# A hybrid decoder layer on eight cores: feed-forward weights cast at their first use, transfers in halves, and the setup in another order

### What does this kernel compute?

```
h = layer_norm(x, ln_in_g, ln_in_b)
z = h @ w_in                                # 1024 -> 1536
y_s5  = s5_mixer(z[..., :512], ...)         # 32 groups, 64-dim complex diagonal state, GELU, GLU
y_lru = rglru_mixer(z[..., 512:1024], z[..., 1024:], ...)   # conv of width 4, gated recurrence
h = layer_norm(ALPHA*h + concat(rms_norm(y_s5), rms_norm(y_lru)) @ w_mix_out, ...)
h = layer_norm(ALPHA*h + cross_attention(h, layer_norm(mem), w_q, w_k, w_v, w_o), ...)
h = layer_norm(ALPHA*h + square(relu(h @ w_ff1)) @ w_ff2, ...)   # 1024 -> 4096 -> 1024
```

### What does the change do?

1. **Feed-forward cast at first use.** `pool_ff` and its semaphores go. The 16 feed-forward tiles become "cast" tiles like all others: cast by POOL into the ring for chunk 0, kept by SP, read in bf16 from chunk 1 on.
2. **Transfers in halves.** `xt`, the residual `R` and the output are moved in two transfers of 1 MB, each with a semaphore of its own. The first half of `xt` is loaded five f steps earlier, once `xc` is free; the first half of the output goes two z steps earlier, after four of the eight scaled tiles.
3. **The setup in another order.** ACT writes the zeros (copies of a broadcast `zero`), POOL none. POOL starts the first four weight casts only when both halves of the first `xt` have landed. On DVE the powers are split from the lag products; the powers, which feed ACT's first steps, stay ahead of the norm of chunk 0, the lag products, tables and `csl` products come behind it. PE transposes `Gall` behind the projection of chunk 0 (step 13, not 3), and ACT's steps move accordingly.

```
     def pe_program():
-            if step == 3:
+            if step == 13:
                 pe_setup_in()
...
     def dve_program():
             if step == 2:
+                dve_setup_powers()
+            elif step == 7:
                 dve_setup_lags()
-            elif step == 7:
+                dve_setup_tables()
                 dve_setup_out()
-                dve_setup_tables()
...
     def act_program():
+        ACT.wait_ge(S["consts"], 1)
+        act_zero(Gall[:].rearrange("p r q h t c -> p (r q h t c)"), 8192)
...
         for step in prologue(act_f):
-            if step == 3:
-                act_setup_lags()
+            if step == 2:
+                act_zero(W4F[:].rearrange("p q h r s -> p (q h r s)"), 8192)
+            elif step == 3:
+                act_setup_powers()
             elif step == 7:
+                ACT.wait_ge(S["su_cn"], 1)
+                ACT.activation(cn, cn, AF.Ln).then_inc(S["su_act"], 1)
+            elif step == 9:
+                act_setup_lags(0)
+            elif step == 11:
+                act_setup_lags(1)
+            elif step == 13:
                 for q in range(16):
...
+                act_zero(W4K[:].rearrange("p q i s -> p (q i s)"), 6144)
-            elif step == 13:
+            elif step == 14:
                 act_setup_out()
...
+    def act_zero(out, n):
+        ACT.activation(out, zero[:].to_broadcast([128, n]), AF.Copy).then_inc(S["su_z"], 1)
...
     def pool_top_up():
-        pool_ff()
...
     def pool_program():
-        POOL.memset(Gall[:], 0.0).then_inc(S["su_z"], 1)
         POOL.wait_ge(S["d_bsl"], 16)
         POOL.wait_ge(S["d_csl"], 16)
+        POOL.wait_ge(S["d_xt0"], 16)
+        POOL.wait_ge(S["d_xt1"], 16)
         for n in range(4):
             first(n)
...
-        POOL.memset(W4F[:], 0.0).then_inc(S["su_z"], 1)
-        POOL.memset(W4K[:], 0.0).then_inc(S["su_z"], 1)
...
+    def sp_input(n, h):
+        SP.dma_start(out=xt[:, 4 * h:4 * h + 4, :], in_=xT_v[:, 4 * h:4 * h + 4, n * NT:(n + 1) * NT]).then_inc(S[f"d_xt{h}"], 16)
...
     def sp_f(n):
-        for _ in range(42):
+        for _ in range(37):
+            yield
+        if n + 1 < NCH:
+            SP.wait_ge(S["l_g1"], 4 * (n + 1))
+            sp_input(n + 1, 0)
+        for _ in range(5):
             yield
         if n + 1 < NCH:
             SP.wait_ge(S["r_out"], 4 * (n + 1))
-            SP.dma_start(out=xt[:], in_=xT_v[:, :, (n + 1) * NT:(n + 2) * NT]).then_inc(S["d_xt"], 16)
+            sp_input(n + 1, 1)
...
     def sp_x(n):
-        if n >= 2:
-            SP.wait_ge(S[f"d_out{n % 2}"], 16 * (n // 2))
-        SP.dma_start(out=R[n % 2][:].rearrange("p a b -> p (a b)"), in_=sc_z[n % 2]).then_inc(S[f"d_zl{n % 2}"], 16)
+        for h in range(2):
+            if n >= 2:
+                SP.wait_ge(S[f"d_out{h}"], 16 * (n - 1))
+            SP.dma_start(out=R[n % 2][:, 4 * h:4 * h + 4, :].rearrange("p a b -> p (a b)"),
+                         in_=sc_z[n % 2][:, 2048 * h:2048 * h + 2048]).then_inc(S[f"d_zl{h}"], 16)
...
+    def sp_out(n, h):
+        SP.wait_ge(S["y_aff"], 8 * n + 4 * h + 4)
...
     def sp_z(n):
-        for _ in range(4):
-            yield
-        SP.wait_ge(S["y_aff"], 8 * (n + 1))
-        SP.dma_start(out=outT_v[:, :, n * NT:(n + 1) * NT], in_=R[n % 2][:]).then_inc(S[f"d_out{n % 2}"], 16)
+        yield
+        yield
+        sp_out(n, 0)
+        yield
+        yield
+        sp_out(n, 1)
         yield
```

More of the change, by code:

```diff
@@ L248, in build_program @@
     sl = ar.new("sl", [128, 3, 16], F32)
+    zero = ar.new("zero", [128, 1], F32)
     SM = ar.new("SM", [128, 26, 16], F32)
@@ L318, in build_program @@
     kept = {}
-    ff_tiles = [(name, k) for name in ("ff1a", "ff2a", "ff1b", "ff2b") for k in range(4)]
     landed = []
@@ L329, in landing @@
         landed.append((S[which], 16 * loads[which]))
[L331 to L335, removed]
     def ring_take(name, k, sem, value):
@@ L342, in ring_take @@
             tiles.append((W32[name][k], "cast", None, (S[sem], value)))
-        elif name.startswith("ff"):
-            tiles.append((WBF[name][k], "ff", ff_tiles.index((name, k)), (S[sem], value)))
         elif (name, k) in kept:
@@ L682, in dve_program @@
         DVE.memset(ones_rms[:], 1.0 / 512.0)
-        DVE.engine_nop().then_inc(S["consts"], 1)
+        DVE.memset(zero[:], 0.0).then_inc(S["consts"], 1)
         DVE.memset(XL[:, :, 0:4], 0.0).then_inc(S["l_head"], 1)
@@ L753, in over_channels, with dve_setup_powers @@
         return v.unsqueeze(3).to_broadcast([128, 16, 8, 16])
-    def dve_setup_lags():
+    def dve_setup_powers():
         a_re, a_im = sl[:, 0, :], sl[:, 1, :]
@@ L795, in dve_setup_lags @@
              pr, pi_, yr, yi, ta, tb)
+        DVE.wait_ge(S["d_vecs"], 16)
+        DVE.tensor_scalar(out=halves[:, 0, :], in0=vecs[:, VC["b_a"]:VC["b_a"] + 4], scalar1=0.5, scalar2=None, op0=ALU.mult)
+        DVE.tensor_scalar(out=halves[:, 1, :], in0=vecs[:, VC["b_x"]:VC["b_x"] + 4], scalar1=0.5, scalar2=None, op0=ALU.mult)
+        DVE.tensor_scalar(out=halves[:, 2, :], in0=vecs[:, VC["b_glu"]:VC["b_glu"] + 4], scalar1=0.5, scalar2=None,
+                          op0=ALU.mult).then_inc(S["consts"], 1)
+        DVE.wait_ge(S["su_act"], 6)
+        DVE.tensor_scalar(out=halves[:, 3, :], in0=halves[:, 3, :], scalar1=1.0, scalar2=None, op0=ALU.add).then_inc(S["su_cn"], 1)
+    def dve_setup_lags():
         DVE.wait_ge(S["d_bsl"], 16)
@@ L805, in dve_setup_lags @@
         DVE.tensor_tensor(out=T3[:], in0=T3[:], in1=T2[:], op=ALU.add).then_inc(S["su_g"], 1)
[L806 to L812, removed]
     def dve_setup_out():
@@ L817, in dve_setup_out @@
         ts(csl[:, 1], csl[:, 1], -1.0, ALU.mult)
-        DVE.wait_ge(S["su_act"], 7)
+        DVE.wait_ge(S["su_act"], 15)
         DVE.tensor_scalar(out=halves[:, 3, :], in0=halves[:, 3, :], scalar1=-4.0, scalar2=None, op0=ALU.mult).then_inc(S["su_cn"], 1)
@@ L821, in dve_setup_out @@
         xr, xi = over_channels(LA[:, 0]), over_channels(LA[:, 1])
-        DVE.wait_ge(S["su_act"], 15)
-        DVE.wait_ge(S["su_g"], 3)
+        DVE.wait_ge(S["su_act"], 14)
         DVE.wait_ge(S["su_G"], 2)
@@ L834, in dve_setup_tables @@
     def dve_setup_tables():
-        DVE.wait_ge(S["su_g"], 5)
+        DVE.wait_ge(S["su_g"], 3)
         tt(COS[:, :, 0], LP[:, 0, :, 0], at["irho"], ALU.mult)
@@ L973, in dve_f @@
     def dve_f(n):
-        DVE.wait_ge(S["d_xt"], 16 * (n + 1))
+        DVE.wait_ge(S["d_xt0"], 16 * (n + 1))
         if n:
@@ L979, in dve_f @@
         yield
+        DVE.wait_ge(S["d_xt1"], 16 * (n + 1))
         DVE.tensor_tensor(out=n_xb[:, 2:4], in0=xt[:, 4:8:2, :], in1=xt[:, 5:8:2, :], op=ALU.add).then_inc(S["n_xb"], 1)
@@ L1200, in act_program, with act_setup_powers @@
         periods(act_f, act_x, act_y, act_z, lambda: None)
-    def act_setup_lags():
+    def act_zero(out, n):
+        ACT.activation(out, zero[:].to_broadcast([128, n]), AF.Copy).then_inc(S["su_z"], 1)
+    def act_setup_powers():
         ACT.wait_ge(S["su_g"], 1)
@@ L1207, in act_setup_lags @@
                 ACT.activation(LA[:, :, :, 4 * h + tl], LP[:, :, :, 7 - 2 * tl - h], AF.Copy).then_inc(S["su_act"], 1)
+    def act_setup_lags(ri):
         ACT.wait_ge(S["su_z"], 1)
[L1209 to L1214, removed]
+        ACT.wait_ge(S["su_g"], ri + 2)
+        for g in range(2):
+            rows = slice(64 * g, 64 * g + 64)
+            ACT.activation(Gall[rows, ri].rearrange("p q h t c -> p (q h t) c")[:, :, 16 * g:16 * g + 16],
+                           (T1, T3)[ri][rows].rearrange("p q t c -> p (q t) c"), AF.Copy).then_inc(S["su_G"], 1)
     def act_setup_out():
@@ L1309, in act_f @@
     def act_f(n):
-        ACT.wait_ge(S["d_xt"], 16 * (n + 1))
         if n:
@@ L1315, in act_f @@
         for h in range(2):
+            ACT.wait_ge(S[f"d_xt{h}"], 16 * (n + 1))
             ACT.activation(n_sq[:, 4 * h:4 * h + 4, :], xt[:, 4 * h:4 * h + 4, :], AF.Square).then_inc(S["n_sq"], 1)
@@ L1514, in pool_top_up @@
             fills["pool"] += 1
[L1516 to L1524, removed]
     def pool_program():
@@ L1571, in pool_affine @@
                 POOL.wait_ge(S[before], m0 + kt + 1)
+            elif kt % 4 == 0:
+                POOL.wait_ge(S[f"d_zl{kt // 4}"], 16 * (n + 1))
             POOL.tensor_scalar(out=r[:, kt, :], in0=r[:, kt, :], scalar1=vc(gname, kt), scalar2=vc(bname, kt),
@@ L1575, in pool_x @@
     def pool_x(n):
-        POOL.wait_ge(S[f"d_zl{n % 2}"], 16 * (n // 2 + 1))
         pool_affine(n, None, 0, "ln_in_g", "ln_in_b", "h0")
@@ L1606, in sp_top_up @@
             if kind != "cast":
[L1607 to L1611, removed]
+                if kind not in ("b", "c") and kind not in seen:
                     SP.wait_ge(S[f"keep{kind % 4}"], 16 * kept_before[kind + 1][kind % 4])
@@ L1630, in sp_program @@
         SP.dma_start(out=csl[:], in_=csl_d).then_inc(S["d_csl"], 16)
-        SP.dma_start(out=xt[:], in_=xT_v[:, :, 0:NT]).then_inc(S["d_xt"], 16)
```

(20 more changed lines are left out.)

2 lines of the change are left out of this document (removed).

### What does the profiler show before the change?

One profiled execution on the slowest core, in us unless ns is written; L12 is line 12 of the kernel. 1 busy time (PEld: TensorE's weight loads), 2 busy tenths in 40 slices (PEclk: granted clock), 3 DMA queues, 4 the chain that ended last, 5 costly groups with the idle time before them and its releaser, 6 DMA issues.

```text
span 2241.4 us, 29940 instructions; the slowest of 8 cores (2222.7 to 2241.4 us)
## 1 busy us (share of the span) xinstructions
PE 1772.2 (79%) x9378; PEld 845.2 (38%) x9548; DVE 1391.0 (62%) x2214; ACT 1097.1 (49%) x1742; POOL 401.7 (18%) x487
## 2 busy tenths in 40 slices
PE   0651616556999999898999899989998989899895
PEld 0350202222444434443444344434443444344342
DVE  7632604467587747785678568856875688454623
ACT  1621604374457535754575457645764576344412
POOL 4110201211221122111311131103110411020100
PEclk9955757778999999999999999999999999999998
DMA  7498897853553566455654655465547553542441
GB/s 139 137 126 165 117 151 171 242 154 113 194 196 138 188 204 212 149 186 174 210 184 168 201 198 171 155 217 194 182 151 225 195 182 135 185 150 76 160 178 57
DMA packets 84201, 377.05 MB, mean 168 GB/s; under 512 B 23120, under 2 KB 23376, under 8 KB 52176
## 3 DMA queue, kind: packets, MB, share of 16 engines
q1 hardware_dynamic: 72928, 335.53, 43.9%
q0 software_dynamic: 11120, 39.60, 12.0%
HBM read 345.67 MB, written 68.16 MB: 185 GB/s over the span
## 4 chain that ended last, share of the span: by engine, by line
PE 58%; DMA 11%; DVE 11%; ACT 7%; issue 6%; POOL 3%; another core or an unknown queue 2%; SPq 2%; DVEq 0%; ACTq 0%; POOLq 0%
PE bank L435 32%; PE bank L655 15%; DMA R<-sc_z 4%; DMA outT<-R 3%; DVE R L873 2%; PE bank L366 2%; DMA bf_mix<-ring 2%; POOL UG L1561 1%; ACT R L1253 1%; DMA UG<-U 1%; PE bank L484 1%; SPq L1665 1%; PE bank L406 1%; PE bank L362 1%
## 5 line engine op out<-in xcount | busy, mean ns | idle before, releaser
L435 PE MATMUL bank<-h2b,ring 128*128 128x512 bf16 x1995 | 457.6, 385 | 40.6 <-ACT rl L1467 30.1
L655 PE MATMUL bank<-ffb,ring 128*128 128x512 bf16 x1995 | 455.5, 382 | 9.1 <-DVE ffb L1126 6.3
L1572 POOL TENSOR_SCALAR R<-R,vecs 128x512 f32<-128x512 f32 x192 | 222.8, 1173 | 996.4 <-ACT h2b L1253 487.4
L435 PEld LDWEIGHTS bank<-h2b,ring 128*128 128x128 bf16 x2048 | 200.6, 99 | 284.7 <-issue 58.1
L655 PEld LDWEIGHTS bank<-ffb,ring 128*128 128x128 bf16 x2048 | 201.2, 99 | 249.9 <-issue 14.7
L1126 DVE TENSOR_TENSOR ffb<-rl 128x512 bf16<-128x512 f32 x256 | 172.5, 692 | 146.0 <-ACT rl L1467 144.6
L435 PE MATMUL bank<-ba,ring 128*128 128x512 bf16 x1000 | 228.4, 382 | 13.1 <-ACT ba L1253 9.0
L1467 ACT ACTIVATE rl<-bank 128x512 f32<-128x512 f32 x256 | 147.9, 595 | 159.7 <-PE bank L435 143.3
L435 PE MATMUL bank<-hb,ring 128*128 128x512 bf16 x752 | 173.2, 384 | 21.5 <-ACT hb L1253 10.3
L1065 DVE SCALAR_TENSOR_TENSOR R<-R,bank 128x512 f32<-128x512 f32 x128 | 85.8, 684 | 154.7 <-POOL R L1572 79.5
L1403 ACT ACTIVATE bb<-R 128x1024 bf16<-128x1024 f32 x64 | 67.4, 1054 | 200.0 <-DVE R L1065 200.0
(11 more groups left out here) (248 smaller groups left out, 2740.2 us busy)
## 6 DMA issues: line engine op xcount, KB each, us to landing
ring<-bf_ff1a SPq DMA_DIRECT2D x32, 1024.0 KB, 6.0
ring<-bf_ff2a SPq DMA_DIRECT2D x32, 1024.0 KB, 6.9
ring<-bf_ff1b SPq DMA_DIRECT2D x32, 1024.0 KB, 5.2
ring<-bf_ff2b SPq DMA_DIRECT2D x32, 1024.0 KB, 6.8
ring<-sc_c SPq DMA_DIRECT2D x28, 896.0 KB, 5.0
ring<-bf_in SPq DMA_DIRECT2D x21, 1024.0 KB, 6.8
xt<-xT SPq DMA_DIRECT2D x8, 2048.0 KB, 9.8
sc_z<-xt SPq DMA_DIRECT2D x8, 2048.0 KB, 11.8
```

Of the source, the lines that this page charges most:

```text
L435: ins = PE.matmul(b[:], w[:, m % 4, kt, :], rhs(kt), start=kt == 0, stop=kt == 7)
L655: ins = PE.matmul(b[:], w[:, m % 2, kt, :], ffb[:, kt, :], start=kt == 0, stop=kt == 15)
L1572: POOL.tensor_scalar(out=r[:, kt, :], in0=r[:, kt, :], scalar1=vc(gname, kt), scalar2=vc(bname, kt), op0=ALU.mult, op1=ALU.add).then_inc(S ...
```

### How fast was the old version?

| | us |
|---|---|
| median of 3 runs | 2244.89 (2240.46 to 2487.45) |
| the profiled execution | 2242.5 |
| its span on the slowest core (core 2) | 2241.4 |
| spans of the eight cores | 2222.7 to 2241.4 |
| PE busy | 1772.2 (79%) |
| DVE busy | 1391.0 (62%) |
| ACT busy | 1097.1 (49%) |
| POOL busy | 401.7 (18%) |

### What happened to the run time?

Change in run time: -4.6%.

The kernel after takes 2140.7 us (median of 4 runs, 2137.3 to 2338.5) where the kernel before took 2243.9 beside it on the same chip (4 runs): a ratio of 0.954, 95% interval 0.952 to 0.956, that is 103 us less. The profiled execution of after has a span of 2139.7 us, on core 2 as before, so rows can be set against each other directly.

What follows compares the result with a forecast made beforehand. The start was taken as bound by waits, the steady part by PE. Start -118, period 2 casts +25, halves -30 and tail -2 make -125 us: 2120 us against 2244.9, range 2065 to 2190.

Steps and rivals of the forecast that it cites:

- the setup order: Start: `W4B` complete at 77 us, 16 us earlier, a lead kept at the `W4K` transfers; bounds 0 and 25.
- the end of period 1: `ff1a` is cast there, where only `w_o` was cast before; the sum has no term for it.
- the halves: Steady part: residual's first half lands earlier, cutting PE's waits and slow clock after them; 30 us saved, bounds 8 and 42.
- The `W4K` transfers: Start, on SP: all eleven take 11 us instead of 47.5 without feed-forward casts in flight; 36 us saved.
- The second `xt`: Start: its load, 53.4 us from issue to use, shortens towards the median of 9.8; 43 us saved, between 30 and 44.
- The keep of `w_mix`: Start: keep of the second tile, 35.9 us on the chain, gets shorter; 23 us saved, between 10 and 27.
- The tail: End of the kernel: half the last output has gone ahead; 2 us saved, bounds 0 and 4.
- the lead at the projection: Start: 50 us gained at the projection, only 16 getting through, as first keeps stand behind SP's wait for `W4B`.
- Period 2: Twelve feed-forward casts fall here and PE waits for ring tiles; 25 us lost, bounds 5 and 82.
- nothing is lost: Period 2: casts landing 15.3 us after issue cost nothing; at 27.8 us they cost 6.8 us a tile, 82 us.
- rival 2: Period 2: casts slow the ring as they slowed the start, costing 82 instead of 25 us: 2177 us; chance 0.13.
- No wait of PE for L1065's residual: Steady part: sign expected in the profile after, with 5 us less a period; PE's waits there were 27.9 us.

Runs made afterwards that it cites:

- the part alone: Kernel before with only the feed-forward casts moved to first use; setup order and whole transfers as before: ratio 0.980, 44 us less.
- The part alone: Kernel before with only the setup in another order; old feed-forward casts and whole transfers kept: 2230.3 us, ratio 0.995.
- all three edits: Kernel after with SP's `W4B` store at step 14, two casts ahead before small transfers, and chunk 1 keeps ahead of the `r_out` wait: 2092 us, ratio 0.9332.
- the same edit: Kernel after with POOL holding two casts ahead instead of four before the small transfers to `U` in chunks 1 and 2: 2120.1 us, ratio 0.945.
- the two kernels shown without them: Kernel after, 2140.7 us, and kernel before with only the feed-forward casts moved to first use, ratio 0.980.

### Why was the prediction nearly right, step by step?

The forecast of 2120 missed by 20.7 us (22.7 in the sum, 125 against 102 to 103). The time fell within the range, and the large terms carried it, but three steps failed: the setup order (6.1 us too much), the end of period 1 (8.1 not seen) and the halves (8.0 too much), 22.2 together.

**Held.** The `W4K` transfers: 36 forecast, 35.9 measured, and the part alone shows the cause. The second `xt`: 43, 41.7. The keep of `w_mix`: 23, 23.5 (from its issue to POOL's refill with `w_q` 15.8 us instead of 36.5, and it is no longer on the chain). The tail: 2, 1.5. ACT's zeros: 7 forecast, 7.01 each for `Gall` and `W4F`, 5.32 for `W4K`. Projection from 42: it began at 43.76. That the lead at the projection would be lost at SP's wait: shown by moving the wait, 19 us in the whole. That the first half of `xt` gives nothing in the steady part: shown.

**The setup order, 16 forecast, 9.9 measured.** The projection began where it was said and ended at 74 instead of 66. The sum took 96 products at the duration of the earlier trace rows, where PE came from other products at full clock. Here it came from a wait of 20.9 us: its 94 recorded products take 25.3 us against 20.8 before, at a granted clock that is a mix of 1.2 and 2.4 GHz (0.79, then 0.90 of full). Before, then after:

```profile
L435 PE MATMUL bank<-hb,ring 128*128 128x512 bf16 x94 | 20.8, 379 | 0.5 <-ACT UG L1342 0.4
92.00:110.00 18.00, 17.51 (x81) 7.87 (x81) 14.63 (x42) 7.84 (x13) 4.65 (x9) 1.00 0.93 296
```

```profile
L426 PE MATMUL bank<-hb,ring 128*128 128x512 bf16 x94 | 25.3, 432 | 26.1 <-ACT hb L1263 20.9 <-ACT UG L1352 3.2 <-ACT XL L1350 1.7
43.00:58.00 15.00, 13.17 (x47) 5.29 (x48) 13.54 (x22) 6.61 (x9) 0.00 (x0) 0.79 0.54 173
58.00:75.00 17.00, 12.91 (x56) 6.05 (x58) 14.53 (x28) 9.70 (x12) 0.00 (x0) 0.90 0.01 1
```

ACT's two pairs of lag copies (3.8 us a pair) and a table load between the evictions cost 4.9 us of waits, where 3 were put. The part alone gives 11 us.

**The end of period 1, nothing forecast, 8.1 lost.** `ff1a` is cast there. The prediction saw that and priced it at nothing; the `U` transfers behind such a cast landed in 17.0 us against 10.1 before on the chain. In after three casts were issued in the 6.1 us before these transfers, in before two in 7.0 us. Limiting the casts ahead took the loss back: from chunk 1 to chunk 2, 196.2 us.

**Period 2, 25 forecast, 24.7 measured.** The size held, in part by luck, and the way to it was half right. The 25 us were meant for the casts alone. Against the kernel with the old casts and the same other parts, whose period 2 takes 223.8 us in the mean of the eight cores, they cost 29.5 us (253.3); the other parts gave back 4.4 in this period (228.2 to 223.8), which the prediction counted only from period 3 on. The text expected PE to wait for ring tiles. On the slowest core of after it waits 2.2 + 1.0 us for feed-forward tiles and 1.7 for `sc_c`, but 17.2 us for `UG<-U`, issued right behind two casts; in the mean of the eight cores 8.5 us for the ring and 14.2 for `UG<-U`. The text had the two kinds of transfer in POOL's queue and priced only that the small ones hold up the casts; the reverse was what PE stood for most. With the small ones put first, 12.8 us of the period go in the mean, and some 15 us of cost stay (238.9 against 223.8 with all three edits), part of it waits for the ring, as forecast.

The DMA share was 0.76, not 0.85, and the casts landed between 9.6 and 12.9 us in the median for three of the four matrices, below the 15.3 at which "nothing is lost" was put; the landing time of a cast was not the right measure. The Trainium skill (DMA: Bandwidth & Descriptors, Queues, rings and completion order) lets engines alternate between queues at packet granularity. SP's loads of the ring, in the other queue, did land later beside the casts (`ring<-bf_in` 8.9 us against 4.8 before, `ring<-bf_mix` 11.1 against 5.4), but not so late that rival 2 came, which gave 2177. The small transfers shared the casts' own queue, where there is no turn to get, and the rows of 18.7 and 1.9 us fit that.

**Halves, 30 forecast for the steady part, 22.0 measured.** Over the same five periods the halves alone gain 25.4 us (34.3 - 8.9). "No wait of PE for L1065's residual" was wrong: it fell from 27.9 to 7.1 us in after, by 20.8, where 30 was put for it and the clock together. Alone the part is worth 34 us in the whole, 2 more than its terms, since it also gains 5.4 us in period 2; in after this gain is inside the sum for period 2.

### What carries over to other kernels?

A queue that serves small transfers for which PE waits should not get large casts ahead of them: look in the timeline at what the same engine issued in the 20 us before. Where two waits of one stretch lie over each other, taking one away pays only up to the other: in period 2 the same edit gave 12.8 of 14.2 us in the mean of the cores, but 6.9 of 15.7 on core 3, which ends last with it. The slowest core can be another one in each execution, so a difference of some us in one stretch is best read on the same core, or on all of them. In an in-order engine a wait and the independent transfers behind it are worth checking one by one: moving one wait by six steps gave a fifth of what the whole change gave.

### What did the runs show of the hardware?

A 32 KB transfer landed in a median of 18.7 us (12.1 to 18.7 over the eight cores) where on the slowest core three and two casts had been issued on its queue in the 6.1 and 1.1 us before, and of 1.9 us (1.9 to 3.2) where on the slowest core the last cast was 7.6 and 18.3 us back. One transfer of 64-byte pieces held SP for 25.9 and 21.1 us beside casts from device memory to device memory, and for 0.7 us in the two kernels shown without them. ACT wrote 8192 zeros a partition in 7.01 us both to f32 and to bf16.
